# First chunk of x in two halves of 256 tokens, a later request for the second chunk, first loads ahead of the branch

### Which function is being tuned?

```python
def hybrid_layer(x, ...):
    h = rms_norm(x, norm_g)
    z = h @ w_in                     # w_in: 2048 x 7168
    a_val, a_glu, a_gate, q, k, v, b_gate = jnp.split(z, SPLIT_POINTS, axis=-1)
    u = a_val * jax.nn.sigmoid(a_glu)
    u = causal_depthwise_conv(u, conv_w, conv_b)
    u = jax.nn.silu(layer_norm(u, conv_norm_g, conv_norm_b))
    y_a = (u @ conv_pw_w + conv_pw_b) * jax.nn.silu(a_gate)
    q = rms_norm(q.reshape(...), q_norm_g)
    k = rms_norm(k.reshape(...), k_norm_g)
    o = dilated_attention_mixture(q, k, v)
    y_b = o.reshape(...) * jax.nn.silu(b_gate)
    return x + jnp.concatenate([y_a, y_b], axis=-1) @ w_out
```

### Which lines change?

The first chunk is loaded in two halves of 256 tokens (a and b, four DMAs each), and squares, sums, inverse root, hT slices and key projections of it are done by halves, each half in its own columns of the same tiles and banks. TensorE does half a of the first key projection piece by piece with the sums of half b between, then half a of projections 1 and 2, then half b of 0, 1 and 2, and both halves of 3 to 7. Squares of the second chunk come one piece per projection from the third on, its inverse root after the seventh, its hT slices in two groups behind the sixth and seventh key output. The second chunk is asked for once wk2 and half b have landed. The remaining wk are asked for once half a has landed. The first two constants, half a, half b and wk0 are asked for ahead of the branch, from tiles that both programs place alike; the masks of program B are now loaded at the start of the attention, as program A does. ScalarE runs one small Square at its start.

```diff
@@ -78,6 +88,11 @@
     with nc.Block() as block:
         @block.sync
         def _(e):
+            second[5](e)
+            T1.go_on("const0", T2)
+            for pc in range(4):
+                T1.go_on(f"xp{pc}", T2)
+                T1.go_on(f"xq{pc}", T2)
             by_half(e, 0)
 
         @block.tensor
@@ -94,12 +109,14 @@
 
         @block.gpsimd
         def _(e):
+            second[6](e)
+            T1.go_on("wk0", T2)
             by_half(e, 4)
     es.close()
     return nc
 
 
-def programs(nc, T, io, PP, A):
+def programs(nc, T, io, PP, early, A):
 
 
     J = 128 if A else 116
@@ -310,9 +330,8 @@
         return "gproj", (GATES.index((name, c)), NGR - 1)
 
     def pool_program(e):
-        for i in range(8):
-            if i == 1:
-                e.wait_ge(*T.at("xp3", 0))
+        e.wait_ge(*T.at("xp3", "a"))
+        for i in range(1, 8):
             e.dma_start(out=wk[i][:], in_=wk_d[i]).then_inc(*T.dma(f"wk{i}", 0))
         for i in range(2):
             e.wait_ge(*T.at("hT", (1, 2 * i + 1)))
@@ -426,8 +445,65 @@
         buf, name = x_of(k)
         for pc in range(4):
             if k >= 2:
-                e.wait_ge(*T.at("hT", (0 if k == 2 else k - 1, pc)))
+                e.wait_ge(*T.at("hT", ("b" if k == 2 else k - 1, pc)))
             e.dma_start(out=buf[pc][:, :, 0:CW[k]], in_=xT[k, pc][:, :, 0:CW[k]]).then_inc(*T.dma(f"{name}{pc}", k))
+
+    def sp_x0(e, part):
+        name, t = ("xp", 0) if part == "a" else ("xq", 256)
+        for pc in range(4):
+            e.dma_start(out=xp[pc][:, :, t:t + 256], in_=xT[0, pc][:, :, t:t + 256]).then_inc(*T.dma(f"{name}{pc}", part))
+
+    def of_chunk0(part):
+
+        return slice(0, 256) if part == "a" else slice(256, 512)
+
+    def act_x0(e, part, pc):
+        if pc >= 2:
+            e.wait_ge(*T.at("ss", (part, pc - 2)))
+        e.wait_ge(*T.at(f"xp{pc}" if part == "a" else f"xq{pc}", part))
+        at = of_chunk0(part)
+        e.activation(out=sqx[pc % 2][:, :, at], in_=xp[pc][:, :, at], func=AF.Square).then_inc(*T.up("sqx", (part, pc)))
+
+    def pe_ss0(e, part, pc):
+        e.wait_ge(*T.at("sqx", (part, pc)))
+        at = of_chunk0(part)
+        for c in range(4):
+            m = e.matmul(bank(5)[:, at], lhsT=onesf, rhs=sqx[pc % 2][:, c, at], start=(pc == 0 and c == 0), stop=(pc == 3 and c == 3))
+        m.then_inc(*T.up("ss", (part, pc)))
+
+    def act_rs0(e, part):
+        e.wait_ge(*T.at("ss", (part, 3)))
+        at = of_chunk0(part)
+        r = rsb[0][:, at]
+        e.activation(out=r, in_=bank(5)[:, at], func=AF.Ln, bias=RMS_EPS, scale=1.0 / D).then_inc(*T.up("rsl", part))
+        e.wait_ge(*T.at("rsl", part))
+        e.activation(out=r, in_=r, func=AF.Exp, scale=-0.5).then_inc(*T.up("rsb", part))
+
+    def dve_hT0(e, part, pc):
+        if pc == 0:
+            e.wait_ge(*T.at("rsb", part))
+        at = of_chunk0(part)
+        for c in range(4 * pc, 4 * pc + 4):
+            m = e.scalar_tensor_tensor(out=hT[:, c, at], in0=xp[pc][:, c % 4, at], scalar=gcol[:, c:c + 1], in1=rsb[0][:, at],
+                                       op0=ALU.mult, op1=ALU.mult)
+        m.then_inc(*T.up("hT", (part, pc)))
+        if not A and part == "b" and pc == 3:
+            e.wait_ge(*T.at("hT", ("b", 3)))
+            e.tensor_copy(out=hT[:, :, 2048:2056], in_=hT[:, :, 504:512]).then_inc(*T.up("tail", 0))
+
+    def pe_k0(e, hp, part, c0, c1):
+
+        at = of_chunk0(part)
+        if c0 == 0 and part == "a":
+            e.wait_ge(*T.at(f"wk{hp}", 0))
+            if hp >= 4:
+                e.wait_ge(*T.at("kTo", (0, hp - 4)))
+        for c in range(c0, c1):
+            if hp == 0 and c % 4 == 0:
+                e.wait_ge(*T.at("hT", (part, c // 4)))
+            m = e.matmul(bank(KB[hp % 4])[:, at], lhsT=wk[hp][:, c, :], rhs=hT[:, c, at], start=(c == 0), stop=(c == 15))
+        if part == "b" and c1 == 16:
+            m.then_inc(*T.up("kproj", (0, hp)))
 
     def sp_k(e, k):
         w = CW[k]
@@ -628,19 +700,22 @@
                 e.dma_start(out=qt_s[hp], in_=vst[hp % 2][:].rearrange("p h e -> p (h e)")[:, 0:LAST]).then_inc(*T.dma(f"vst{hp % 2}", ("q", hp)))
 
     def pe_kv(e):
-        e.wait_ge(*T.at("const0", 3))
+        e.wait_ge(*T.at("const0", 1))
         for pc in range(4):
-            pe_ss(e, 0, pc)
-
+            pe_ss0(e, "a", pc)
+        for pc in range(4):
+            pe_k0(e, 0, "a", 4 * pc, 4 * pc + 4)
+            pe_ss0(e, "b", pc)
+        for hp in (1, 2):
+            pe_k0(e, hp, "a", 0, 16)
         def after_k(k):
             def do(hp):
                 if hp:
                     pe_knorm(e, k, hp - 1)
                 elif k == 1:
                     pe_knorm(e, 0, 7)
-                if k == 0 and 1 <= hp < 3:
-                    pe_ss(e, 1, 2 * hp - 2)
-                    pe_ss(e, 1, 2 * hp - 1)
+                if k == 0 and 3 <= hp < 7:
+                    pe_ss(e, 1, hp - 3)
                 if hp == 7 and 2 <= k < NK - 1:
                     pe_ss1(e, k + 1)
             return do
@@ -653,7 +728,11 @@
                     pe_ss1(e, 2)
             return do
 
-        pe_k(e, 0, after_k(0))
+        for hp in range(8):
+            if hp >= 3:
+                pe_k0(e, hp, "a", 0, 16)
+            pe_k0(e, hp, "b", 0, 16)
+            after_k(0)(hp)
         pe_k(e, 1, after_k(1))
         pe_v(e, 0, after_v(0))
         pe_v(e, 1, after_v(1))
@@ -686,10 +765,9 @@
                 act_finish(e, k, hp - 1)
             elif k == 1:
                 act_finish(e, 0, 7)
-            if k == 0 and hp < 2:
-                act_xnorm(e, 1, 2 * hp)
-                act_xnorm(e, 1, 2 * hp + 1)
-            if k == 0 and hp == 2:
+            if k == 0 and 2 <= hp < 6:
+                act_xnorm(e, 1, hp - 2)
+            if k == 0 and hp == 6:
                 act_rs(e, 1)
             if 2 <= k < NK - 1 and hp < 4:
                 act_xnorm(e, k + 1, hp)
@@ -711,9 +789,12 @@
                 act_rs(e, 2)
 
     def act_kv(e):
-        for pc in range(4):
-            act_xnorm(e, 0, pc)
-        act_rs(e, 0)
+        e.wait_ge(*T.at("onesk", 0))
+        e.activation(out=kln[1][:, 0:1], in_=onesk[:, 0:1], func=AF.Square)
+        for part in "ab":
+            for pc in range(4):
+                act_x0(e, part, pc)
+            act_rs0(e, part)
         act_k(e, 0)
         act_k(e, 1)
         act_v(e, 0)
@@ -724,11 +805,13 @@
         act_qs(e)
 
     def dve_kv(e):
-        e.wait_ge(*T.at("const0", 3))
         e.memset(onesk[:], 1.0).then_inc(*T.up("onesk", 0))
-        for pc in range(4):
-            e.wait_ge(*T.at(f"xp{pc}", 0))
-            dve_hT(e, 0, pc)
+        e.wait_ge(*T.at("const0", 1))
+        for part in "ab":
+            for pc in range(4):
+                dve_hT0(e, part, pc)
+        e.wait_ge(*T.at("const4", len(CONSTS) - 1))
+
         def dve_k(k):
             for hp in range(8):
                 if hp % 4 == 0 and k:
@@ -736,8 +819,9 @@
                 e.wait_ge(*T.at("krs", (k, hp)))
                 e.scalar_tensor_tensor(out=kTo[hp // 4][:, hp % 4, 0:CW[k]], in0=bank(KB[hp % 4])[:, 0:CW[k]], scalar=qkg[:, 1:2], in1=kln[hp % 2][:, 0:CW[k]],
                                        op0=ALU.mult, op1=ALU.mult).then_inc(*T.up("kTo", (k, hp)))
-                if k == 0 and 2 <= hp < 6:
-                    dve_hT(e, 1, hp - 2)
+                if k == 0 and 5 <= hp < 7:
+                    dve_hT(e, 1, 2 * hp - 10)
+                    dve_hT(e, 1, 2 * hp - 9)
 
         def dve_v(k):
             for m in range(len(MT[k])):
@@ -1078,8 +1162,8 @@
 
     def sp_attn(e):
         e.wait_ge(*T.at("gproj", (15, NGR - 1)))
+        e.dma_start(out=masks[:], in_=io["masks"].rearrange("k p n -> p k n")).then_inc(*T.dma("const0", "masks"))
         if A:
-            e.dma_start(out=masks[:], in_=io["masks"].rearrange("k p n -> p k n")).then_inc(*T.dma("const0", "masks"))
             for g in range(4):
                 sp_v1(e, 0, g)
             e.dma_start(out=maskt[:], in_=io["maskt"]).then_inc(*T.dma("const4", "maskt"))
@@ -1650,13 +1734,22 @@
             e.wait_ge(*T.at(f"ost{n % 4}", n))
 
 
+    def sp_start(e):
+        for k, (dst, src) in enumerate(CONSTS[:2]):
+            e.dma_start(out=dst, in_=src).then_inc(*T.dma("const0", k))
+        sp_x0(e, "a")
+        sp_x0(e, "b")
+
+    def pool_start(e):
+        e.dma_start(out=wk[0][:], in_=wk_d[0]).then_inc(*T.dma("wk0", 0))
+
     def sp_program(e):
-        for k, (dst, src) in enumerate(CONSTS[:4]):
-            e.dma_start(out=dst, in_=src).then_inc(*T.dma("const0", k))
-        sp_x(e, 0)
+        for k, (dst, src) in enumerate(CONSTS[2:], 2):
+            e.dma_start(out=dst, in_=src).then_inc(*T.dma("const4", k))
+        e.wait_ge(*T.at("wk2", 0))
+        for pc in range(4):
+            e.wait_ge(*T.at(f"xq{pc}", "b"))
         sp_x(e, 1)
-        for k, (dst, src) in enumerate(CONSTS[4:], 4):
-            e.dma_start(out=dst, in_=src).then_inc(*T.dma("const4", k))
```

(47 more changed lines are left out.)

### What did one profiled run look like?

The page is one execution under the profiler, slowest core; times in us unless marked ns, Lnnn a source line. Parts: engine busy times, 40 slices in busy tenths (PEclk is TensorE's granted clock), DMA queues, the critical chain, the costliest instruction groups (busy, mean ns, idle before and its releaser), DMA issues.

```text
span 1485.6 us, 27961 instructions; the slowest of 8 cores (1469.2 to 1485.6 us)
## 1 busy us (share of the span) xinstructions
PE 1439.6 (97%) x10396; PEld 737.2 (50%) x10396; DVE 594.2 (40%) x860; ACT 616.7 (42%) x951; POOL 281.3 (19%) x216
## 2 busy tenths in 40 slices
PE   3999999999999999999999999999999999989998
PEld 0444444444544554455555544444556666654443
DVE  2422243234131233333333271000778888863224
ACT  2642524424513344112222365522768888862000
POOL 1003403403401000333543300000122222201000
PEclk8999999999999999999999999999999999999999
DMA  8881441342349011333344469782476898976896
GB/s 263 162 221 36 142 145 45 128 142 53 115 76 173 25 40 39 74 81 66 81 98 84 83 80 125 156 147 64 128 165 167 230 249 246 238 217 171 207 261 218
DMA packets 204812, 202.11 MB, mean 136 GB/s; under 512 B 109760, under 2 KB 176960, under 8 KB 202240
## 3 DMA queue, kind: packets, MB, share of 16 engines
q1 hardware_dynamic: 182064, 147.80, 36.0%
q0 software_dynamic: 15664, 39.85, 16.7%
q10 hardware_dynamic: 6944, 12.59, 2.9%
HBM read 182.17 MB, written 57.87 MB: 162 GB/s over the span
## 4 chain that ended last, share of the span: by engine, by line
PE 88%; DMA 7%; DVE 2%; ACT 1%; issue 1%; SPq 1%; DVEq 0%; ACTq 0%
PE PP L564 15%; PE PP L545 14%; PE PP L788 14%; PE PP L833 7%; PE PP L578 7%; PE PP L1207 6%; PE PP L1589 5%; DMA b_y_s<-b_sw 5%; PE PP L1316 4%; PE PP L1195 4%; PE PP L1388 3%; PE PP L1378 3%; PE PP L1584 2%; DMA out<-b_otv 2%; PE PP L805 1%; DMA b_xp<-xT 1%
## 5 line engine op out<-in xcount | busy, mean ns | idle before, releaser
L545 PE MATMUL PP<-b_hT,b_wk 128*128 128x512 bf16 (+1 forms) x1024 | 225.5, 375 | 6.8 <-DVE b_hT L525 6.8
L564 PE MATMUL PP<-b_wv,b_hT 128*128 128x512 bf16 (+1 forms) x1024 | 223.5, 379 | 0.0
L1428 ACT ACTIVATE b_pt<-PP 128x1024 bf16<-128x1024 f32 x192 | 191.3, 1005 | 64.4 <-PE PP L1316 63.9
L788 PE MATMUL PP<-b_hT,b_ring 128*128 128x472 bf16 x1024 | 208.0, 362 | 0.0
L1518 DVE TENSOR_TENSOR b_pt<-b_pt,b_masks 128x1024 bf16<-128x1024 bf16 x192 | 129.8, 692 | 187.1 <-ACT b_pt L1428 186.5
L833 PE MATMUL PP<-b_hT,b_ring 128*128 128x464 bf16 x1024 | 201.3, 359 | 1.8 <-ACT b_mixa L926 1.0
L564 PEld LDWEIGHTS PP<-b_wv,b_hT 128*128 128x128 bf16 (+1 forms) x1024 | 102.6, 100 | 120.0 <-issue 3.1
L545 PEld LDWEIGHTS PP<-b_hT,b_wk 128*128 128x128 bf16 x1024 | 100.8, 99 | 122.5 <-issue 14.8
L788 PEld LDWEIGHTS PP<-b_hT,b_ring 128*128 128x128 bf16 x1024 | 100.1, 98 | 103.2
L833 PEld LDWEIGHTS PP<-b_hT,b_ring 128*128 128x128 bf16 x1024 | 99.9, 98 | 102.7 <-issue 3.1
L411 POOL TENSOR_TENSOR b_wcv<-b_tapc,b_half 128x6144 bf16<-128x6144 f32 x8 | 85.1, 10633 | 270.8 <-DMA b_tapc<-taps 154.3
(11 more groups left out here) (90 smaller groups left out, 1558.0 us busy)
## 6 DMA issues: line engine op xcount, KB each, us to landing
b_ring<-wsm POOLq DMA_DIRECT2D x32, 512.0 KB, 7.8
b_xp<-xT SPq DMA_DIRECT2D x16, 928.0 KB, 8.5
out<-b_otv SPq DMA_DIRECT2D x56, 256.0 KB, 5.6
b_xp<-xT SPq DMA_DIRECT2D x12, 1024.0 KB, 10.7
b_xr<-xres SPq DMA_DIRECT2D x42, 256.0 KB, 5.7
b_part_s<-b_otv SPq DMA_DIRECT2D x42, 256.0 KB, 5.8
b_vcl<-b_v_s SPq DMA_DIRECT2D x64, 128.0 KB, 3.3
b_mixa<-wo POOLq DMA_DIRECT2D x8, 1024.0 KB, 13.0
```

The costliest lines, as they stand in the source:

```text
L545: m = e.matmul(bank(KB[hp % 4])[:, 0:CW[k]], lhsT=wk[hp][:, c, :], rhs=hx(k)[:, c], start=(c == 0), stop=(c == 15))
L564: m = e.matmul(bank(6 + cb)[0:rows], lhsT=hx(k)[:, c, MT[k][0] * mt:MT[k][0] * mt + rows], rhs=wv[cb][:, c, :], start=(c == 0), stop=(c == ...
L788: m = e.matmul(bank(b + n % 2)[:, 0:w_], lhsT=w[:, ck, :], rhs=hT[:, ck, a:a + w_], start=(ck == 0), stop=(ck == 15))
L1428: e.activation(out=both(n, pt[n % 4][:]), in_=both(n, PP[n % 2][:]), func=AF.Exp, scale=0.125).then_inc(*T.up("exp", n))
```

### What were the times without the change?

| what | us |
| --- | --- |
| time, median of 3 runs (lowest to highest) | 1488.4 (1482.81 to 1532.54) |
| time of the profiled execution | 1487.2 |
| its span on core 3, the slowest, an odd core | 1485.6 |
| spans of the even cores 0, 2, 4, 6 | 1471.1, 1469.2, 1473.6, 1471.7 |
| spans of the odd cores 1, 3, 5, 7 | 1479.1, 1485.6, 1481.8, 1481.8 |
| TensorE busy, core 3 | 1439.6 |
| VectorE busy, ScalarE busy, GpSimd busy, core 3 | 594.2, 616.7, 281.3 |

### What happened to the run time?

Change in run time: +0.68%.

The changed kernel is slower: 1497.01 us against 1488.64 us, both medians of 8 runs, with a ratio of 1.0068 (95% interval 1.0048 to 1.0088). That is about 10 us (0.0068 times 1488.6), where 4 us of gain were forecast. Two of the changed kernel's eight runs had one die at a lower clock and took 1635 and 1683 us; the ratios, here and in the experiments, leave such runs out.

The account below looks back on a forecast made before the run. TensorE was taken as the bound after 36.17 us. A gain of 10 us, less 7 for slices, less about 1 for small waits, plus about 2 for earlier requests, gave 4 us: 1484 us, range 1475 to 1492 us.

Parts of the forecast that it names:

- about 1 us of small waits: Around the second chunk's loading and the attention start: waits for shared DMA engines and for masks, about 1 us lost.
- the gain of 10 us: First chunk: TensorE's gapless stretch starts about 7 us sooner, with about 3.5 us of half projections already done.
- The term for the exposed slices: Second chunk's first projection: TensorE waits about 7 us, in pieces, for slices after the later inverse root.
- The 2 us for the earlier first request: Kernel start: the first loads being requested earlier gains about 2 us.
- strongest rival: Key projections: wk3 to wk7 and second chunk starve one another, slices stay exposed; about 1493 us, no separate chance given.

### Why was the prediction wrong?

**The main cause is the late request of the second chunk.** The change holds it back until the third key weight has landed, and so puts it behind seven key weights already issued: it was asked for at 31.75 us instead of 6.79 us, and its first piece landed at 49.5 us, when TensorE was already waiting for it. That edit made alone in the kernel before gave a ratio of 1.0088 (1.0059 to 1.0116), against 1.0068 for the whole change, and moved the start of the odd cores' value projections by 10 us, against 13 us. With the second chunk asked for ahead of the key weights (at 11.6 us, whole loads, the computation by halves kept, its work in the old places) the ratio was 1.0013 (0.9990 to 1.0037). This second run loads the first chunk in whole pieces too, so it does not part the request from the form of the loads. In it TensorE waited for the key weights instead, and the odd cores' value projections still started 9 us later than before; so at that point it gave back only 4 us of the 13. How much of a delay at the values reaches the end differs between the kernels by several microseconds. The part that was traced lies in the gate projections (205.4 us in place of 207.6 to 209.0 us) and in a stop of TensorE of 3.5 to 5.4 us late in attention that two odd cores of the kernel before had; why it comes and goes is open.

The forecast had seen that a later second chunk shares the DMA engines with the weights, and allowed about 1 us of small waits for it, masks included; the waits of TensorE for it came to 7 us when this edit stood alone, with 2.4 us more for matmuls that followed at a granted clock of 0.50 and 0.70, and to 3.6 us and 1.4 us in the changed kernel, where the second chunk's squares and sums stand later.

**The step that failed first is the gain of 10 us.** The prediction put the landing of half a (the first 256 tokens of the first chunk) at 12 to 13 us, the end of all slices of hT at 29 us and so TensorE's gapless stretch 7 us sooner. Measured on core 3, the last piece of half a landed at 18.8 us, only 1.8 us ahead of where the whole chunk had landed, and the slices ended at 38.4 us, 2.4 us later than the 36.03 us of the kernel before. Three things made up the difference:

- The rate. Windows from 10 to 15 us on core 3, the last two columns being the busy share of the DMA engines and GB/s. First the kernel before, with 2 KB packets and the partner at 85 GB/s:

```profile
10.00:15.00 5.00, 0.00 (x0) 0.00 (x0) 0.00 (x0) 2.88 (x2) 0.00 (x0) 1.00 1.01 419
```

  The changed kernel, half pieces in 1 KB packets, both cores of the pair loading at once (the partner, core 2, at 297 GB/s):

```profile
10.00:15.00 5.00, 1.31 (x6) 0.71 (x7) 0.00 (x0) 2.11 (x2) 0.00 (x0) 1.00 0.97 305
```

  The changed kernel with its first loads put back behind the branch (1 KB packets, the partner at 83 GB/s):

```profile
10.00:15.00 5.00, 2.03 (x8) 0.90 (x9) 0.00 (x0) 3.17 (x3) 0.00 (x0) 1.00 1.09 357
```

  The whole loads ahead of the branch (2 KB packets, the partner at 339 GB/s):

```profile
10.00:15.00 5.00, 0.00 (x0) 0.00 (x0) 0.00 (x0) 1.06 (x1) 0.00 (x0) 1.00 1.00 327
```

  The engines are full in all four. With small packets the rate is 62 under the 419 GB/s, with the partner loading 92, with both 114.
- The slices. Sixteen of 256 columns took 6.42 us, so a chunk's 32 take 12.84 us, where 16 of 512 columns had taken 10.7 us; between the halves VectorE stood idle another 3.4 us, since the sums of half b were queued between half a's projections. Timeline of core 3 of the changed kernel, with the idle time at the end of the second line:

```profile
22.22 6.42 DVE L487 SCALAR_TENSOR_TENSOR b_hT<-xp,gcol,b_rsb 128x256 bf16<-128x256 f32 x16 [19.30 <-ACT b_rsb L480]
32.02 6.42 DVE L487 SCALAR_TENSOR_TENSOR b_hT<-xp,gcol,b_rsb 128x256 bf16<-128x256 f32 x16 [3.38 <-ACT b_rsb L480]
```

- The clock. The gaps around half b's slices were followed by a projection that took 3.58 us at a granted clock of 0.53, where the same 16 matmuls took 1.91 us at 1.00 right behind it.

What was left of the gain: without the wait of 3.61 us for the second chunk's first piece and the 1.4 us of slow clock behind it, the first chunk's projections would have ended near 66.8 us instead of 68.56 us, a gain of 2 us and not 10.

**The term for the exposed slices was right in kind and near in size.** The second chunk's slices were to end up behind the first chunk's last projections instead of between them. Forecast were 7 us of waits in the second chunk's first projection; measured were 8.5 us, and 1.4 us of slow clock in the next. But while the request was late it was no independent loss: with squares, sums and slices of the second chunk put back in their old places alone the values started just as late (109.5 to 111.7 us, against 110.3 to 112.2 us), because TensorE then waited for the pieces. The sum with measured terms is 2 us of gain less 5.0 us (pieces and clock) less 9.9 us (slices and clock), about 13 us later at the values, of which the time of the whole kernel shows 10.

**The 2 us for the earlier first request did not show.** Issued ahead of the branch, the first loads of both cores of a pair went out at 2.0 us. In the kernel before, the even core's first load of x was issued only at 11.59 us (timeline of core 0 of the kernel before):

```profile
5.96 3.67 SPq L1655 DMA_DIRECT2D a_gcol<-gcol  x1
...
11.59 2.65 SPq L430 DMA_DIRECT2D a_xp<-xT  x4
```

The odd core had asked at 4.71 us. Each trace counts from its own core's first instruction, so the lead of the odd core, about 7 us, holds if the two start together. The rates agree with it: from 10 to 15 us core 3 moved 419 GB/s and its partner 85 GB/s. Putting the loads back behind the branch moved the odd cores' values 3.6 us forward in the changed kernel and 4 us in the kernel with whole loads. The whole time did not resolve it: ratios 1.0053 against 1.0068, and 1.0016 against 1.0013. Why the end does not follow was not found; the even cores start their values 5 to 7 us later in that case, though they end 7 to 10 us before the odd ones in the mean.

**The other side was named with a reason that is half right.** The forecast's strongest rival was 1493 us, by weights and second chunk starving one another while the slices stay exposed. The slices did stay exposed (8.5 us), and the time is near, but TensorE stood for the second chunk and not for the weights. The masks were not tried alone. The whole kernels with them moved and the second chunk asked for early are at 1.0013 and 1.0016, so they and the computation by halves together bring no gain clear of noise and cost less than 0.4% by the intervals.

### What carries over to other kernels?

- A transfer of which the consumer is far away can still be urgent: here, with the DMA engines full, what had been queued ahead of it decided when it landed. Before holding a load back, add up the bytes in front of it and find the first instruction, of any in-order engine, that needs it.
- Splitting the first transfer pays only if the half really lands sooner. Read the rate with the smaller packets, the time its issue takes on the queue (here 15 us instead of 2 us) and what that pushes back, and the fixed cost of splitting the vector work.
- Where two cores share memory, look at both timelines. A lead of the slower core may come from a branch alone, and an "earlier" issue on both cores gives it away.

### What did the runs show of the hardware?

- With packets of 2 KB core 3 moved 419 to 428 GB/s from 10 to 15 us while the other core of its pair moved 85 to 88 GB/s. When both loaded (339 GB/s on the other) it moved 327 GB/s, and 347 GB/s in the next 5 us. The Trainium skill, "HBM Reference", section "Specifications (TRN2)", gives about 425 GB/s for a core streaming alone and a share of about 358 GB/s with both. The first figure agrees with these traces; the second was nearly reached here, at 347 GB/s.
- Packets of 1 KB in place of 2 KB went with 357 GB/s instead of 419 GB/s from 10 to 15 us while the partner hardly loaded, and with 305 GB/s instead of 327 GB/s when it did.
- The issue of eight half pieces of 512 KB kept SyncE's queue of core 3 for 14.5 to 15.6 us (10.40 us with the loads behind the branch), that of the first four whole pieces for 2.0 to 2.5 us. The four issues of the second chunk took 2.57, 5.11 and 6.22 us where they began between 6.8 and 11.6 us, with the first chunk still landing, and 1.75 to 2.51 us where they began after 24 us.
- The second chunk, asked for at 30.87 us with weights outstanding, came in between 42.0 and 56.7 us, in pieces 3 to 6 us apart, while the key weights issued from 20.66 us on took up to 30.9 us to land. The Trainium skill, "DMA: Bandwidth & Descriptors", section "Queues, rings and completion order", says that each DMA engine takes turns among the queues that hold work for it, a packet at a time; a packet in that section is a group of descriptors. The trace agrees in that the chunk neither went ahead of the weights nor waited for all of them in that run.
- The two programs behind the branch did not start together: by each core's own count, SyncE of the odd cores issued its first DMA at 2.65 to 2.78 us in the kernel before, that of the even cores at 5.6 to 6.3 us, and the even core's first constant alone kept the queue for another 3.5 to 4.5 us.
